# Score rows between the value tiles, value compression two rows later, and eight more buffers for late weights

## The diff under test

- Stage 0's four score rows stand behind value tiles 1, 2, 3 and 4, the first three with an item of key compression behind them, and use one pair of PSUM banks; value tiles use three banks in turn, and ScalarE and VectorE take the rows' and tiles' work in the same order.
- Value compression stands behind the first two rows of stage 1. The rows of later stages and the output products have new places (`AFTER`, `OUTPUT_AT`); the lag between a key tile's transposition and its product is 3 tiles, with 4 copies.
- The output pieces 0 to 5 are loaded behind the value compression's weights into raw buffers 30 to 35, which lie in the area of the split buffers, and are split beside the key tiles (`AHEAD`) instead of before the first exponentials. GpSimd makes the low parts of 0, 1, 3 and 5 instead of 0, 1, 2 and 5.
- The late pieces get more raw buffers (27 before, 38 after, six of these for output pieces alone); selected probabilities and the memory's split copy move to make room.

```diff
-LATE = (WOUT[4:5] + [("memT2", 0), ("memT2", 1), WOUT[5]] + WV[:2] + WOUT[6:] + WV[2:4] + many("wq", 8) + WV[4:] + many("wo", 8))
-SOON = WOUT[:4]
-PIECES = EARLY + [KEPT] + KEYS + CK[:2] + SOON[:2] + CK[2:3] + SOON[2:] + CK[3:] + CV + LATE + MLP
+LATE = ([("memT2", 0), ("memT2", 1)] + WV[:2] + WOUT[6:] + WV[2:4] + many("wq", 8) + WV[4:] + many("wo", 8))
+SOON = WOUT[:6]
+PIECES = EARLY + [KEPT] + KEYS + CK + CV + SOON + LATE + MLP
 
 UNSPLIT = ("memT", "wk", "a", "g", "p", "q", "ck", "cv")
 STORED = ("memT", "x", "memT2")
-POOLED = (("wout", 0), ("wout", 1), ("wout", 2), ("wout", 5))
+POOLED = (("wout", 0), ("wout", 1), ("wout", 3), ("wout", 5))
...
-RAW_KB = [172, 176, 180, 88, 92, 96, 64, 68, 78, 72, 76, 82, 141, 145, 86, 100, 113, 149, 153, 36, 32, 28, 16, 20, 121, 125, 117]
+RAW_KB = [172, 176, 180, 88, 92, 96, 64, 68, 78, 72, 76, 82, 141, 145, 86, 100, 113, 149, 153, 36, 32, 28, 16, 20, 0, 4, 8, 12, 133, 137,
+          40, 44, 48, 52, 56, 60, 121, 125]
...
-                         (CK, (0, 1), ()), (SOON[:1], (8,), (1,)), (SOON[1:2], (11,), (0,)), (SOON[2:], (24, 25), (5, 6)),
-                         (CV[:2], (0, 1), ()), (CV[2:], (0, 2), ()),
-                         (LATE, (8, 11, 12, 1, 2, 0, 6, 7, 9, 13, 14, 15, 16), (0, 1, 5, 6, 7)),
-                         (MLP, (0, 1, 2, 6, 7, 8, 9, *range(11, 24)), (0, 1, 5, 6, 7))):
+                         (CK, (0, 1), ()), (CV[:2], (0, 1), ()), (CV[2:], (2, 12), ()),
+                         *(([piece], (30 + i,), (s,)) for i, (piece, s) in enumerate(zip(SOON, (1, 0, 5, 1, 0, 6)))),
+                         (LATE, (24, 25, 26, 27, 0, 1, 2, 12, 6, 7, 9, 14, 13, 28, 29, 15, 16), (0, 1, 5, 6, 7)),
+                         (MLP, (0, 1, 2, 6, 7, 9, *range(12, 21), 8, 11, 36, 37, 21, 22, 23), (0, 1, 5, 6, 7))):
         unused = order_r - 0.5
         if part is LATE:
-            front = [8, 11, 12, 1, 2, 8, 26, 0, 6, 7, 9, 13, 14, 15, 16]
+            front = {s: n - len(rs) for n, s in enumerate(rs)}
...
-AFTER = ((-1, 0, 1, 2), (-1, 0, 1, 2), (-1, 0, 1, 3), ())
+AFTER = {(0, -1): ((1, 0), (1, 1)), (0, 0): ((1, 2),), (0, 1): ((1, 3),), (0, 6): ((2, 0),), (0, 7): ((2, 1),), (1, 0): ((2, 2),),
+         (1, 1): ((2, 3),), (1, 4): ((3, 0),), (1, 5): ((3, 1),), (2, 1): ((3, 2),), (2, 2): ((3, 3),)}
...
-LAG, NPT = 4, 5
+LAG, NPT = 3, 4
...
-AHEAD = dict(zip([("tile", 3, t) for t in range(1, 5)], LATE[1:5]))
+AHEAD = dict(zip([("tile", s, t) for s, t in ((0, 2), (0, 4), (1, 2), (2, 5), (2, 6), (2, 7), (3, 0), (3, 1), (3, 2), (3, 3))],
+                 SOON + LATE[:4]))
+OUTPUT_AT = {(2, 4): 0, (2, 5): 1, (2, 6): 2, (3, 0): 3, (3, 3): 4}
...
-    p_sel = at("p_sel", [P, QPK, SEQ], F32, 0)
+    p_sel = [at("p_sel_a", [P, 2, SEQ], F32, 78), at("p_sel_b", [P, 2, SEQ], F32, 121)]
     p_win = at("p_win", [P, QPK, WKEYS], F32, 16)
-    PT_KB = (27, 31, 35, 121, 125)
+    PT_KB = (27, 31, 35, 117)
...
-    m2h, m2l = at("m2h", [P, KC, MEM], F32R, 0), at("m2l", [P, KC, MEM], F32R, 8)
+    m2h, m2l = at("m2h", [P, KC, MEM], F32R, 78), at("m2l", [P, KC, MEM], F32R, 121)
...
+        def value_bank(t):
+
+            return (2, 3, 6)[t % 3]
+
+        def tile_bank(n):
+
+            return (4, 6)[n % 2] if n < 4 else (5, 4, 6)[(n - 4) % 3]
+
+        def score_pair(n):
+
+            return pair(n % 2 if n >= QPK else 0)
...
-            if slot in (8, 11):
-                eng.wait_ge(gate_mm, 1)
-                wait_split(eng, ("vc", 0))
-            elif slot in (24, 25):
-                eng.wait_ge(k_lod, 4)
-            elif slot == 12:
+            if slot in (8, 11, 36, 37):
+                eng.wait_ge(used, USE_NO["wv", 7])
+            elif slot in (28, 29):
+                eng.wait_ge(at_["max"], QPK * len(SUB))
+            elif slot >= 24:
                 eng.wait_ge(used, USE_NO["v", 1])
-            elif slot == 26:
-                eng.wait_ge(used, USE_NO["cv", 3])
...
-            low_part(("wout", 0))
-            low_part(("wout", 1))
-            low_part(("wout", 2))
...
+                    if (s, r) == (1, 3):
+                        low_part(("wout", 0))
+                        low_part(("wout", 1))
+
+            low_part(("wout", 3))
             low_part(("wout", 5))
...
-            for t in range(NT):
+
+            def value_tile(t):
+
                 ts = slice(t * P, (t + 1) * P)
-                if t == 3:
-                    pe.wait_ge(cv["ca"], 1)
-                    channel_mean(ca, ps[:, 7, 0:P], cv["mean"])
-                if t == 6:
-                    pe.wait_ge(cv["sq"], 2)
-                    channel_mean(ch[:, :, 0:P], ps[:, 7, P:2 * P], cv["var"])
-                if t >= 4:
-                    pe.wait_ge(v_lo, t - 3)
+                if t >= 3:
+                    pe.wait_ge(v_lo, t - 2)
                 for k in range(KC):
                     hi, lo = wv[k // 4]
-                    last = three_pass(ps[:, t % 4, 0:2 * P], xh[:, k, ts], xl[:, k, ts], hi[:, k % 4, :], lo[:, k % 4, :], k == 0, k == KC - 1)
+                    last = three_pass(ps[:, value_bank(t), 0:2 * P], xh[:, k, ts], xl[:, k, ts], hi[:, k % 4, :], lo[:, k % 4, :],
+                                      k == 0, k == KC - 1)
                 if t < NT - 1:
                     last.then_inc(v_mm, 1)
                 else:
                     last.then_inc(used, 2)
-                if 4 <= t < NT - 1:
-                    compress_hidden(0, t - 3)
-
 
             def score_row(s, r):
                 g, kind = SUB[s]
                 n = s * QPK + r
-                if n >= 2:
-                    pe.wait_ge(at_["exp"], n - 1)
-                sc, h = pair(n % 2), QPK * g + r
+                if n >= 1:
+                    pe.wait_ge(at_["exp"], n if n <= QPK else n - 1)
+                if n == QPK + 1:
+                    pe.wait_ge(v_lo, NT)
+                sc, h = score_pair(n), QPK * g + r
...
-                if n >= 3:
+                if n in (2, 3):
+                    pe.wait_ge(at_["pt_l"], n - 1)
...
+            pe.wait_ge(cv["ca"], 1)
+            channel_mean(ca, ps[:, 7, 0:P], cv["mean"])
+            value_tile(0)
+            value_tile(1)
+            pe.wait_ge(cv["sq"], 2)
+            channel_mean(ch[:, :, 0:P], ps[:, 7, P:2 * P], cv["var"])
             pe.wait_ge(qt_h, 4)
             pe.wait_ge(qt_l, 4)
             pe.wait_ge(k_hi, 2)
             pe.wait_ge(k_lod, 2)
-            pe.wait_ge(v_lo, 6)
             score_row(0, 0)
-            compress_hidden(1, 0)
-            pe.wait_ge(v_lo, NT)
+            compress_hidden(0, 1)
+            value_tile(2)
             score_row(0, 1)
-            compress_hidden(1, 1)
+            compress_hidden(0, 2)
+            value_tile(3)
             score_row(0, 2)
+            compress_hidden(0, 3)
+            value_tile(4)
+            score_row(0, 3)
+
+            pe.wait_ge(pool_done, 2)
+            pe.wait_ge(gate_ev, 1)
+            for c in range(2):
+                last = nc.tensor.matmul(ps[:, 5, c * P:(c + 1) * P], pw[:, c, :], pm[:, c, :], start=True, stop=True)
+            last.then_inc(cv["pool"], 1)
+            pe.wait_ge(cv["silu"], 1)
+            for m in range(2):
+                for c in range(2):
+                    last = nc.tensor.matmul(ps[:, 5, (2 + m) * P:(3 + m) * P], cpw[:, c, m * P:(m + 1) * P], ca[:, c, :],
+                                            start=c == 0, stop=c == 1)
+            last.then_inc(cv["pw"], 1)
+            value_tile(5)
             pe.wait_ge(cp["gelu"], 1)
             for ht in range(2):
                 last = nc.tensor.matmul(ps[:, 4, 256:382], cw2k[:, ht, :, :], hid_c[0][:, ht, :], start=ht == 0, stop=ht == 1)
             last.then_inc(cp["kc"], 1)
-
-            pe.wait_ge(pool_done, 2)
-            pe.wait_ge(gate_ev, 1)
-            for c in range(2):
-                last = nc.tensor.matmul(ps[:, 6, (2 + c) * P:(3 + c) * P], pw[:, c, :], pm[:, c, :], start=True, stop=True)
-            last.then_inc(cv["pool"], 1)
-            compress_hidden(1, 2)
-            score_row(0, 3)
-            pe.wait_ge(cv["silu"], 1)
-            for m in range(2):
-                for c in range(2):
-                    last = nc.tensor.matmul(ps[:, 7, (2 + m) * P:(3 + m) * P], cpw[:, c, m * P:(m + 1) * P], ca[:, c, :],
-                                            start=c == 0, stop=c == 1)
-            last.then_inc(cv["pw"], 1)
-            compress_hidden(1, 3)
+            value_tile(6)
+            value_tile(7)
...
-                    if (s, k) == (2, 0):
+                    if (s, k) == (2, 1):
                         pe.wait_ge(cp["vc_l"], 1)
                     score_row(s, k)
+                    if s == 1:
+                        if k == 0:
+                            pe.wait_ge(cv["pool_l"], 2)
+                            pe.wait_ge(cv["pw_l"], 2)
+                        for i in (2 * k, 2 * k + 1) if k < 2 else ():
+                            compress_hidden(1, i)
                 else:
```

(137 more changed lines are left out.)

94 lines of the change are left out of this document (41 added, 53 removed).

## What the kernel has to compute

```python
def reference(x, mem, ...):                       # x (1, 1024, 1024), mem (1, 256, 1024)
    h = rms_norm(x, mix_pre_g[l])
    proj = h @ w_in[l]
    u_pool, u_conv, q, kv, gate_logits = jnp.split(proj, offsets, axis=-1)
    k_c, v_c, k_s, v_s, k_w, v_w = ...            # 2 key/value groups of 64, 8 query heads
    y_pool = pool_mixer(u_pool, ...)
    y_conv = conv_mixer(u_conv, ...)
    y_nsa = nsa_mixer(...)    # gated sum of three softmaxes: compressed (63 keys), selected (1024), window (640)
    mix = jnp.concatenate([y_pool, y_conv, y_nsa], axis=-1) @ w_out[l]
    x = x + rms_norm(mix, mix_post_g[l])
    # cross-attention of 4 heads into mem: wq, wk, wv, wo (each 1024 x 1024)
    x = x + rms_norm(o @ xa_wo[l], xa_post_g[l])
    h = rms_norm(x, mlp_pre_g[l])
    y = jnp.square(jax.nn.relu(h @ mlp_w1[l])) @ mlp_w2[l]   # 1024 x 4096, 4096 x 1024
    x = x + rms_norm(y, mlp_post_g[l])

def compress(kv, pos, w1, w2):                    # for k_c and for v_c
    return jax.nn.gelu(flat @ w1) @ w2            # flat: 63 blocks x (32 * 64)
```

## The kernel as it stood

| | before |
|---|---|
| median of 3 executions | 371.64 us (370.99 to 385.91) |
| profiled execution | 369.68 us |
| its span, slowest core | 367.9 us (cores 361.5 to 367.9) |
| mean granted TensorE clock, per core | 0.992 to 0.998 |
| busy TensorE / VectorE / ScalarE / GpSimd | 343.7 / 263.6 / 233.4 / 56.1 us |
| moved by DMA | 79.67 MB, mean 217 GB/s |

### Its profile

How to read it: one execution, slowest core, us unless ns; L and a number is a source line. 1 busy time by engine, 2 the same in 40 slices (tenths; PEclk the granted TensorE clock), 3 DMA queues, 4 the chain that set the end, 5 groups by cost and what they waited for, 6 DMA issues and landing times.

```text
span 367.9 us, 4953 instructions; the slowest of 8 cores (361.5 to 367.9 us)
## 1 busy us (share of the span) xinstructions
PE 343.7 (93%) x1810; PEld 288.0 (78%) x1810; DVE 263.6 (72%) x465; ACT 233.4 (63%) x329; POOL 56.1 (15%) x76
## 2 busy tenths in 40 slices
PE   2799999999999999879879999999999999999993
PEld 1588986788899998767758787888868888888772
DVE  0576927959648228789877588565799989798793
ACT  1464405439843157487768469548888998877971
POOL 2020060000003005665662101000020000000000
PEclk9999999999999999989999999999999999999999
DMA  5999997294406135930340299995899999999941
GB/s 122 337 344 293 349 308 259 55 123 130 172 3 195 28 109 178 328 123 2 116 167 4 98 278 349 282 381 160 251 293 286 307 340 306 305 341 328 370 184 57
DMA packets 24984, 79.67 MB, mean 217 GB/s; under 512 B 4055, under 2 KB 5479, under 8 KB 24960
## 3 DMA queue, kind: packets, MB, share of 16 engines
q1 hardware_dynamic: 23920, 76.21, 64.6%
q0 software_dynamic: 1040, 3.15, 3.6%
HBM read 78.88 MB, written 0.76 MB: 216 GB/s over the span
## 4 chain that ended last, share of the span: by engine, by line
PE 59%; issue 27%; DMA 5%; ACT 3%; DVE 3%; POOL 2%; SPq 0%; DVEq 0%; POOLq 0%; ACTq 0%
PE ps L389 11%; PE ps L390 10%; PE ps L391 10%; PE ps L623 8%; PE ps L641 4%; DMA raw<-in_memT 3%; PE ps L713 2%; DMA raw<-in_wout 2%; PE ps L778 2%; PE ps L684 2%; PE ps L790 1%; PE ps L791 1%; PE ps L969 1%; DVE ps L1629 1%; PE ps L952 1%
## 5 line engine op out<-in xcount | busy, mean ns | idle before, releaser
L1384 DVE TENSOR_TENSOR w_l<-raw,w_h 128x1024 fp32r<-128x1024 f32 x57 | 67.4, 1222 | 19.4 <-ACT w_h L1067 18.7
L1067 ACT ACTIVATE w_h<-raw 128x1024 fp32r<-128x1024 f32 x62 | 63.5, 1053 | 8.1 <-DMA raw<-in_wout 3.4
L1382 DVE SCALAR_TENSOR_TENSOR w_l<-raw,sm,w_h 128x1024 fp32r<-128x1024 f32 x40 | 49.0, 1279 | 4.3 <-ACT w_h L1065 4.2
L1065 ACT ACTIVATE w_h<-raw,sm 128x1024 fp32r<-128x1024 f32 x40 | 44.8, 1148 | 7.4 <-PE ps L391 4.5
L623 PE MATMUL ps<-mT,raw 128*128 128x256 f32 x128 | 32.6, 418 | 9.7 <-DMA raw<-in_wk 7.3
L623 PEld LDWEIGHTS ps<-mT,raw 128*128 128x128 f32 x128 | 26.7, 211 | 14.6 <-DMA raw<-in_wk 7.3
L389 PE MATMUL ps<-w_h,aT_h 128*128 128x512 f32 x76 | 30.1, 396 | 0.1
L391 PE MATMUL ps<-w_h,aT_l 128*128 128x512 f32 x76 | 29.6, 390 | 0.0
L390 PE MATMUL ps<-w_l,aT_h 128*128 128x512 f32 x76 | 29.6, 389 | 0.0
L389 PE MATMUL ps<-w_h,hidT_h 128*128 128x512 f32 x64 | 25.1, 393 | 0.2 <-DVE hidT_l L1763 0.2
L391 PE MATMUL ps<-w_h,hidT_l 128*128 128x512 f32 x64 | 24.9, 390 | 0.0
(11 more groups left out here) (289 smaller groups left out, 813.3 us busy)
## 6 DMA issues: line engine op xcount, KB each, us to landing
raw<-in_w SPq DMA_DIRECT2D x64, 512.0 KB, 19.2
raw<-in_in_t SPq DMA_DIRECT2D x10, 512.0 KB, 10.0
raw<-in_xT SPq DMA_DIRECT2D x8, 512.0 KB, 10.9
raw<-in_wout SPq DMA_DIRECT2D x8, 512.0 KB, 6.3
raw<-in_wv SPq DMA_DIRECT2D x8, 512.0 KB, 9.7
raw<-in_wq SPq DMA_DIRECT2D x8, 512.0 KB, 6.5
raw<-in_wo SPq DMA_DIRECT2D x8, 512.0 KB, 13.1
raw<-in_wk SPq DMA_DIRECT2D x7, 512.0 KB, 9.9
```

Of the source, the lines that this page charges most:

```text
L1065: A(w_h[s][:, :], src, ACT.Copy, scale=smc(gain, k)).then_inc(hi_done, 1)
L1067: A(w_h[s][:, :], src, ACT.Copy).then_inc(hi_done, 1)
L1382: V.scalar_tensor_tensor(low, src, smc(gain, k), high.bitcast(F32), ALU.mult, ALU.subtract).then_inc(lo_done, 1)
L1384: V.tensor_tensor(low, src, high.bitcast(F32), ALU.subtract).then_inc(lo_done, 1)
```

## A guess before measuring

TensorE was taken as the attention's bound engine, kept waiting, with MLP transfers at full DMA share. 4.5 us of idle and 1 us of clock gained, about 1 us of new waits: net 4.5, 371.6 - 4.5 = 367 us, range 363 to 371.

## Measured

The edit cost 2.3% of the run time.

| | before | changed |
|---|---|---|
| ratio to before, 95% interval | 1 | 1.0227 (1.018 to 1.0274) |
| lowest of 4 executions | 370.4 us | 378.84 us |
| median of 4 executions | 371.31 us | 388.05 us |
| profiled execution, its span | 369.68 us, 367.9 us | 379.96 us, 378.2 us |
| mean granted TensorE clock, per core | 0.992 to 0.998 | 0.982 to 0.990 |

The kernel became 2.3% slower, about 8.4 us. Two of the four changed executions ran with some cores at a much lower clock, which is why the median lies so high; the ratio leaves such executions out. VectorE and ScalarE do the same work as before, and TensorE has the same 1810 matmuls, so the time did not go into more work: over the span of the slowest core TensorE's idle time rose from 24.2 to 30.8 us, and its busy time by 3.7 us, some of it at a lower granted clock.

The account below looks back on a forecast made before the run.

Parts of the forecast that it names:

- a gain of 4.5 us in the attention: Attention stage: net of idle time removed, clock regained and new waits, taking 371.6 us to 367 us.
- The step that failed: MLP: eight more buffers, filled while the queue is at 0.02 to 0.29, should pay for TensorE arriving earlier; no size given.
- the MLP transfers run at a share of 1.00 and 322 GB/s: MLP: transfers at full DMA share, so a TensorE that arrives earlier drains the buffers sooner; no time given.
- 4.5 us of TensorE's idle time: Attention, 140 to 200 us: 4.5 of TensorE's 7.7 us idle expected to go.
- The second term: Attention: about 1 us back in new waits, from the three-tile lag and the first rows' single pair of banks.
- The place of the idle time: Score rows after the eight value tiles: idle starts with ScalarE at output piece 4's split, whose transfer takes 7.69 us.
- 1 us was to be given back: Attention, first 30 us from 140 us: 1 us of the 1.7 us lost to TensorE's lower granted clock expected to go.
- The rival, waits for banks at the value tiles: Eight value tiles each wait some 0.7 us for a bank, attention gain lost: 5.6 us added, 377 us; no separate chance.

## Looking back

### Why the prediction was wrong

The prediction said 367 us (363 to 371), a gain of 4.5 us in the attention and none lost behind it. The kernel took 2.27% (1.8 to 2.7%) more.

**The main cause: the transfers of the MLP's weights were issued late.** The step that failed said that eight more buffers, filled while the queue is nearly idle, would pay for the data that an earlier TensorE needs. It counted buffers and did not ask which of them the MLP can use, nor in which order they come free. Of the eight, four (24 to 27) lie where the MLP keeps its transposed hidden values and two (28, 29) where it keeps its activations, so the MLP's own list grew from 20 to 22 only. And what the cross-attention put in those four (wv 5 to 7 and wo 0 at the end) gives the MLP no buffer back. Its fifth piece was therefore given the buffer of wo 1, which came free at 257.0 us, instead of that of wv 7 (241.3 us). The queue issues in order. The six pieces behind waited for wo 2 to 7, and eleven with fresh buffers stood behind all seven: they were issued at 266.7 to 275.0 us, and at 244.5 to 258.7 us once they were put ahead. The DMA engines were idle for some 11 us at 247 to 258 us. The fifth piece landed 10.0 us later than before and the last one 10.3 us later, since from 290 us on the transfers ran at a share of 0.99 and nothing could be made up. The MLP took 99.0 us instead of 91.8. With the order of the MLP's buffers alone changed it took 91.8 us again on all cores, and the ratio to the kernel before fell from 1.0227 to 1.0043. With seven late waits alone put into the kernel before, that kernel became 1.27% slower (0.65 to 1.89%) and its MLP 97.3 us long. So the cause is shown from both sides: taken out of the changed kernel, and put into the kernel before.

**That the MLP transfers run at a share of 1.00 and 322 GB/s was read rightly, and its meaning was not followed through.** It says that a queue that falls behind cannot catch up. The Trainium skill, "HBM Reference", section Specifications (TRN2), gives an effective rate of about 358 GB/s per core, where two cores share one memory's bandwidth. Windows of 20 us in the MLP had 312 to 350 GB/s before and 300 to 331 in the changed kernel, which agrees; single slices of 0.65 us at 236 to 262 us went above it, up to 422 and 441 GB/s.

**The attention: 4.5 us were to be gained, 2.9 us were lost.** The prediction let 4.5 us of TensorE's idle time go and put the new waits at about 1 us. The second term was mis-sized. The largest waits of TensorE in this stage on the profiled core (total us, times, longest), before:

```profile
PE ps L778 <- POOL p_sel L569: 2.6, 2, 1.4
PE ps L778 <- DVE pt_l L1670: 1.6, 3, 0.8
PE ps L761 <- DVE kw L1650: 1.5, 1, 1.5
PE ps L807 <- DVE hid_ck L1593: 0.9, 1, 0.9
```

and in the changed kernel:

```profile
PE ps L801 <- DVE pt_l L1707: 5.0, 4, 3.5
PE ps L813 <- DVE pt_l L1707: 1.6, 2, 1.0
PE ps L415 <- ACT p_win L1209: 1.1, 1, 1.1
PE ps L738 <- DMA raw<-in_cv: 0.9, 1, 0.9
```

With the smaller ones (1.2 and 1.3 us) they sum to 7.8 and 9.9 us. Of the old waits 5.6 us went: those for normalised probabilities (p_sel fell from 2.6 to 0.4), for the window keys and for the GELU of the keys. In their place came 7.7 us. The low copies of key tiles (pt_l) make 6.6 us now, where they made 1.6: 3.5 us at one tile, whose copy stands behind the GELU and an exponential, and 2.65 us in the last ten microseconds of key tiles, where splits of 1.2 to 1.7 us stand ahead of copies. The first output product waits 1.1 us for an exponential, and a value compression weight, which may only be loaded once the value tiles are done, costs 0.9 us.

The place of the idle time was misread too. The prediction saw it start in the block of score rows behind the value tiles, held by ScalarE's wait for output piece 4, whose transfer takes 7.69 us. That wait did go, but it was 3.4 us long, and it stood behind two of the four exponentials. The line of the page of before:

```profile
L1067 ACT ACTIVATE w_h<-raw 128x1024 fp32r<-128x1024 f32 x62 | 63.5, 1053 | 8.1 <-DMA raw<-in_wout 3.4
```

Up to the end of the first key tile's transposition TensorE stood idle 2.1 to 3.7 us before, over the eight cores (median 2.5), and 0 to 0.9 us in the changed kernel (median 0.1). So the rows between the value tiles took nearly all that they could reach, and that was 2.4 of the 4.5 us forecast. The rest of the idle time lies in the key tiles behind, up to the last product of one, where it rose from 5.3 to 9.1 us (medians).

**The clock: 1 us was to be given back, and more was lost.** The first drop stayed (0.83 at 160 to 170 us, 1.7 us), and a second came with the new idle time at the end of the key tiles (0.93 and 0.90, 1.7 us together). Over the eight cores, from the first transposition to the last output product, the lower clock took 1.7 us before and 3.4 us in the changed kernel, as medians.

**The rival, waits for banks at the value tiles, did not happen.** The value tiles, with the scores of four rows and three items of key compression between them, ran with TensorE busy 10.00 of 10 us in each stretch from 110 to 140 us. The time came out slower by another way than the one named.

**What of the attention's gain could be had.** Three changes were tried on top of the mended order of buffers. Moving three output products beside the late splits left 2.03 of 2.63 us idle at 200 to 210 us. Putting two exponentials behind copies cut a wait from 3.5 to 1.3 us and made one of 2.2 us. Both runs had the ratio that they started from (1.0044 and 1.0039, against 1.0043). With both together, and no wv splits between key tiles, the key-tile stretch took 49.4 us against 52.1 before, but TensorE then waited 2.6 us for the low part of wv that had been moved out, and the kernel took 369.4 and 369.6 us, level with before (368.0 to 371.6 us beside it). So the interleaving can shorten the key tiles. VectorE's and ScalarE's splits have to stand somewhere, and each place that was tried here cost TensorE about as much. Whether another order keeps the 2.7 us stays open. That the remaining 1.6 us of loss (ratio 1.0043) come from the waits listed above is read from the traces; no run took them all out.

### What to carry to other kernels

Buffers are worth what their order of release allows: list for each transfer which piece must leave first, and when it leaves in the trace, above all for the first transfers of the stage that runs at full DMA rate. In a queue that issues in order, put the buffers that are free already ahead of those that wait. A wait removed from a chain through two busy engines is a gain only when the next wait on them is earlier too, so look for what else is due on those engines in the same microseconds. And look where the idle time lies before saying what a move can win: up to the first key tile there were 2.5 us of it, in the key tiles behind 5.3 us.

### What was not expected of the hardware

A short idle time can cost more than its own length. After the 3.5 us wait the changed kernel's next 10 us had a clock of 0.83, which is 10 x 0.17 / 0.5 = 3.4 us at the lower of the two levels (1.2 GHz instead of 2.4). The 2.65 us of idle at 200 to 210 us, in three pieces of 1.0, 0.6 and 1.0 us, came with a clock of 0.93 and were followed by 0.90. With only the order of the MLP's buffers changed, the same idle time on the profiled core came with 0.81 and was followed by 0.85, a loss of 1.9 + 1.5 us. It differs from core to core: on the eight cores of that run, with the same program, the time from the first transposition to the last output product was 64.6 to 67.7 us. And idle time did not always bring a lower clock. In the kernel before, two of the eight cores kept the full clock through the key tiles with 6.5 us idle there. With two exponentials behind copies and no wv splits between key tiles, all eight did, with 5.5 us idle there and, on the profiled core, no wait over 1.3 us.
